# The third gate and up chunk of an FFN in seven half products, and the token sums one unit sooner

## The edit

Two numbers are changed. The third gate and up chunk (number 2, counted from 0) becomes one of the half-product kind, and the last two token steps move from behind units 8 and 9 to behind units 7 and 8.

```diff
-    FIRST = 3
+    FIRST = 2
...
-        plan += [(ffn, s) for s in ffn.STEPS if (v == (10, 15, 17, 18, 19)[s[1]] if s[0] == "last" else u == at[s[0]] + ((3, 4, 6, 8, 9)[s[1]] if s[0] == "turned" else 0))]
+        plan += [(ffn, s) for s in ffn.STEPS if (v == (10, 15, 17, 18, 19)[s[1]] if s[0] == "last" else u == at[s[0]] + ((3, 4, 6, 7, 8)[s[1]] if s[0] == "turned" else 0))]
```

## The computation

```
h = _rmsnorm(x, p['g_pre_ffn']) * (1.0 + sc2) + sh2
f = (jax.nn.silu(h @ p['w_ffn_gate']) * (h @ p['w_ffn_up'])) @ p['w_ffn_down']
x = x + g2 * _rmsnorm(f, p['g_post_ffn'])
```

## Where the time went without the edit

| what | value |
|---|---|
| median of 3 runs | 1724.87 us (1724.69 to 1725.22) |
| profiled execution, its own time | 1723.55 us |
| its span, first to last instruction | 1721.4 us |
| PE busy | 1679.3 us, 98% of the span |
| DVE busy | 1012.9 us, 59% |
| ACT busy | 639.9 us, 37% |
| mean granted clock of PE | 0.993 of full speed |

### One profiled run, no edit

One profiled execution on the slowest core, in us unless ns is written; L12 is line 12 of the kernel. 1 busy time (PEld: TensorE's weight loads), 2 busy tenths in 40 slices (PEclk: granted clock), 3 DMA queues, 4 the chain that ended last, 5 costly groups with the idle time before them and its releaser, 6 DMA issues.

```text
span 1721.4 us, 29185 instructions
## 1 busy us (share of the span) xinstructions
PE 1679.3 (98%) x11296; PEld 1543.0 (90%) x11296; DVE 1012.9 (59%) x1860; ACT 639.9 (37%) x1306; POOL 86.4 (5%) x160
## 2 busy tenths in 40 slices
PE   6999999999999999999999999999999999999997
PEld 4879899887999997899998899999999999999996
DVE  3745357564655654444434434455567788878886
ACT  5523333335333331333333343232443343343342
POOL 0000000000222220000000000000010000000001
PEclk8999999999999999999999999999999999999998
DMA  9862243575434345835546755445331232233224
GB/s 344 309 222 85 96 132 114 157 225 179 154 132 142 126 139 191 278 113 161 184 139 207 250 192 190 158 156 168 100 122 49 74 87 85 83 90 95 77 74 159
DMA packets 237752, 259.79 MB, mean 151 GB/s; under 512 B 14791, under 2 KB 212871, under 8 KB 235568
## 3 DMA queue, kind: packets, MB, share of 16 engines
q1 hardware_dynamic: 213550, 228.88, 41.7%
q10 hardware_dynamic: 24066, 29.06, 4.8%
HBM read 196.73 MB, written 61.17 MB: 150 GB/s over the span
## 4 chain that ended last, share of the span: by engine, by line
PE 60%; issue 29%; PEld 3%; DMA 2%; DVE 2%; SPq 1%; ACT 1%; POOLq 0%; POOL 0%; DVEq 0%; ACTq 0%; PEldq 0%
PE pj_acc L478 10%; PE pj_acc L479 10%; PE pj_acc L480 10%; PE pj_acc L490 5%; PE pj_acc L492 5%; PE pj_acc L491 5%; PE mx L1942 2%; PE mx L1452 1%; PEld pj_acc L480 1%; PEld pj_acc L478 1%; PEld pj_acc L479 1%; DMA pj_raw<-in_w_in 1%; PE mx L2430 1%; DMA hd_w<-in_w_ada 1%; PE mx L2421 1%
## 5 line engine op out<-in xcount | busy, mean ns | idle before, releaser
L478 PE MATMUL pj_acc<-pj_act_hi,pj_lo 128*128 128x320 f32 x1176 | 378.6, 322 | 2.1 <-DVE pj_lo L397 1.0
L480 PE MATMUL pj_acc<-pj_act_hi,pj_hi 128*128 128x320 f32 x1176 | 363.3, 309 | 0.0
L479 PE MATMUL pj_acc<-pj_act_lo,pj_hi 128*128 128x320 f32 x1176 | 363.1, 309 | 0.0
L478 PEld LDWEIGHTS pj_acc<-pj_act_hi,pj_lo 128*128 128x128 f32 x1176 | 220.9, 188 | 23.3 <-issue 19.9
L479 PEld LDWEIGHTS pj_acc<-pj_act_lo,pj_hi 128*128 128x128 f32 x1176 | 221.1, 188 | 3.8 <-issue 3.3
L480 PEld LDWEIGHTS pj_acc<-pj_act_hi,pj_hi 128*128 128x128 f32 x1176 | 220.8, 188 | 0.0
L397 DVE TENSOR_TENSOR pj_lo<-pj_raw,pj_hi 128x1024 fp32r<-128x1024 f32 (+1 forms) x136 | 165.6, 1221 | 84.9 <-ACT pj_hi L388 81.1
L490 PE MATMUL pj_acc<-pj_lo,pj_act_hi 128*128 128x256 f32 (+1 forms) x560 | 190.4, 340 | 3.2 <-DVE pj_lo L397 2.6
L492 PE MATMUL pj_acc<-pj_hi,pj_act_hi 128*128 128x256 f32 (+1 forms) x560 | 184.4, 329 | 0.0
L491 PE MATMUL pj_acc<-pj_hi,pj_act_lo 128*128 128x256 f32 (+1 forms) x560 | 184.0, 329 | 0.0
L388 ACT ACTIVATE pj_hi<-pj_raw 128x1024 fp32r<-128x1024 f32 (+1 forms) x136 | 141.7, 1052 | 37.3 <-PE pj_acc L480 30.4
(11 more groups left out here) (437 smaller groups left out, 3236.8 us busy)
## 6 DMA issues: line engine op xcount, KB each, us to landing
pj_raw<-in_w_in SPq DMA_DIRECT2D x50, 1024.0 KB, 5.7
ar_w<-in_w_ada SPq DMA_DIRECT2D x16, 1024.0 KB, 7.4
pj_raw<-in_w_ffn_gate SPq DMA_DIRECT2D x22, 512.0 KB, 4.0
pj_raw<-in_w_ffn_up SPq DMA_DIRECT2D x22, 512.0 KB, 5.4
pj_raw<-in_w_ffn_down SPq DMA_DIRECT2D x11, 1024.0 KB, 5.0
hd_w<-in_w_ada SPq DMA_DIRECT2D x16, 512.0 KB, 11.8
pm<-pj_tm_out ACTq DMA_DIRECT2D x30, 256.0 KB, 2.0
pt<-pj_cm_out ACTq DMA_DIRECT2D x48, 160.0 KB, 1.8
```

The costliest lines, as they stand in the source:

```text
L478: nc.tensor.matmul(out, lo[:, k, col], ahi[:, k, tok], start=(k == 0), stop=False)
L479: nc.tensor.matmul(out, hi[:, k, col], alo[:, k, tok], start=False, stop=False)
L480: last = nc.tensor.matmul(out, hi[:, k, col], ahi[:, k, tok], start=False, stop=(k == KT - 1))
```

## Timing with the edit

Run time stayed within half a per cent, up by 0.27%.

| | before | changed | changed, once more |
|---|---|---|---|
| median of the timed runs, us | 1724.80 (9 runs) | 1729.90 (9 runs) | 1729.56 (8 runs; before 1724.59, 24 runs) |
| ratio to before, 95% interval | 1 | 1.0027 [1.0018, 1.0036] | 1.0029 [1.0019, 1.0040] |
| profiled execution: time, span, us | 1723.55, 1721.4 | 1728.21, 1726.2 | span 1726.4 |
| granted clock, mean of the span | 0.993 | 0.991 | 0.992 |

The ratio stands for 4.7 us [3.1, 6.2]; the medians lie 5.1 us apart. The prediction was 1728.1 us, a range of 1725.6 to 1730.2.

The account below looks back on a forecast made before the run. PE, working with hardly a stop, was taken to bound the kernel. Savings of 1.76 and 1.24 us against new waits gave 1.86 us later; with 1.4 for the clock, 3.26 us on the median: 1728.1 us, range 1725.6 to 1730.2.

Parts of the forecast that it names:

- PE's saving: Third chunk: seven half products make 84 matmuls instead of 96, twelve fewer at 0.147 us, 1.76 us less.
- The old wait: Start of the third chunk: PE's wait for the weights' low parts and the slow restart go, 1.24 us less.
- Half product 1: Third chunk: PE waits 0.63 us for the bank that unit 7's late product reads, plus 0.10 us restart.
- Half product 3: Third chunk: PE waits 4.04 us for the tokens' last low part, late in DVE's queue, plus 0.10 us restart.
- The sum without the clock: At the down product's start: savings and waits together make it 1.86 us later than before.
- The clock: Around the 4.0 us gap: PE's clock falls to 1.2 GHz for a stretch, costing 1.4 us, bounds 0 and 2.9.
- One place later … PE would wait longer.: Third chunk: with the fourth token step one place later, the last difference comes behind blocks 4 to 6; no size given.
- Half product 6 holds by 0.4 us: End of the third chunk: DVE's sum frees the needed bank at about 1322.9, PE comes at 1323.35, so no wait.
- No wait in chunks left alone: Outside the third chunk: a wait appearing in chunks that were left alone would prove the forecast wrong.
- the long low stretch: Rival: the low clock lasts long or begins after PE's restart, 1.86 + 2.9 = 4.76 us later, 1729.6; chance 0.14.
- that the additions hide: Rival: DVE's added work is done before PE wants it, only savings of 3.0 us remain, 1721.9; chance 0.06.
- that the clock stays high: Rival: the wait comes but PE's clock does not fall, 1.86 us later, 1726.7; chance 0.14.

Follow-up runs that it names:

- run 4: The changed kernel with the last two token steps both behind unit 8 instead of 7 and 8; ratio to before 1.0029.
- run 2: The changed kernel with 24 more matmuls into a bank nobody reads, behind half product 2, filling PE's wait; ratio to before 1.0010.
- run 5: The changed kernel with earlier token steps, two tables: behind units 3, 4, 5, 7, 7, ratio to before 1.0001; behind 3, 3, 4, 7, 7, ratio 0.9995.
- run 3: The changed kernel with 12 more matmuls into an unread bank behind half product 2; one execution only, fourth chunk 1.92 us later than before.
- the steps alone: The kernel before with only the last two token steps moved to behind units 7 and 8, third chunk left plain; ratio to before 0.9997.
- the fourth chunk's blocks later: The changed kernel with token steps 3, 3, 4, 7, 7, down's second block one unit later, fourth chunk's blocks 0 to 3 later; ratio to before 0.9990.

## Looking back

### Why the prediction was right, and where not

- **PE's saving, −1.76 us.** Right: 84 matmuls at a spacing of 0.147 us.
- **The old wait, −1.24 us.** Right: half product 0 starts 0.15 us behind the last plain matmul.
- **Half product 1, +0.73 us.** Right: from 0 to 1 PE takes 2.48 us instead of 1.76.
- **Half product 3, +4.14 us.** Right: from number 2 to number 3 PE takes 5.89 us, 4.13 more than 1.76. DVE's list was right instruction by instruction: its last low part starts at 1316.86 where 1316.46 was forecast, and FFN began 0.36 us later in that execution.
- **The sum without the clock, +1.86 us.** Measured with PE kept busy: 1.97.
- **The clock, +1.4 us.** This is the term that was mis-sized. It measured 2.18 us in one execution and 1.54 in another, within the bounds of 0 and 2.9. The row of 3.4 us fitted the second; in the first the stretch was of the long kind and two of its 6.8 us lay in the wait. "By the first gap it would start about where PE restarts" was right for the second alone. That the clock falls at all was read from one execution: the same gap of 2.44 us left it high in three of the thirteen profiles, and where it fell there the stretch cost some 1.7 us, near the 1.55 of the working (last section). The Trainium skill (TensorE: Matmul & The Clock Gate, section "Wait — 56ns, not 53.3ns?") gives N ÷ 1.2 GHz for the spacing at the lower level, an estimated 0.267 us for 320 columns; the trace agrees with 0.267.
- **"One place later … PE would wait longer."** Wrong: 4.06 us against 3.97 (run 4). I had added DVE's instructions up to the last difference, not up to the last low part, whose sum doesn't change.
- **Half product 6 holds by 0.4 us.** Right here, and only behind the long wait: with the clock high (run 2) 0.6 us are left; with PE on time it lacks 1.4 us (run 5).
- **No wait in chunks left alone.** Wrong in the letter: 0.63 us late. It took the place of 0.60 us before, so it changes no sum. That the two are alike is luck.
- **The total.** 1.86 + 1.4 = 3.26 us forecast, 4.15 and 3.53 in the two traces, 4.7 and 5.0 by the ratios, whose intervals hold both traces' numbers; why the timed runs lie above the traces stays open. The median of 1729.9 is above the forecast's own range, on the side of the long low stretch.

The rivals: that the additions hide fell with PE's 3.97 us; that the clock stays high fell with both profiles. The long low stretch came in one of them, at a lower price than its 2.9 us.

### What to carry to other kernels

When a change takes work from the engine that bounds and gives it to one that runs a queue in written order, list that queue from the last common instruction to the part that the bounding engine wants: such a list gave the wait to 0.1 us. Order the queue by when each part is wanted, and go on until the next wait has no successor, since here it moved from the tokens' low part to a bank, to a copy, and then away. A wait of some us on TensorE can cost more than itself, and that second price differs from execution to execution; a range for it is better than a value.

### What the hardware showed

**When the clock falls.** The gap of 2.44 us of the earlier trace rows lies ahead of the FFN, so all thirteen profiles have it, in the same code. In ten the clock fell 0.1 to 1.5 us after PE's restart and stayed low for 3.4 us. In three it stayed high: the steps alone, PE kept busy, and the fourth chunk's blocks later. The first of these, with the clock of the 5 us behind the gap:

```profile
432.74 0.39 PE L490 MATMUL pj_acc<-pj_lo,pj_act_hi 128*128 128x256 f32 x1 [2.44 <-DVE pj_lo L397]
```

```profile
432.74:437.74 5.00, 5.00 (x43) 5.00 (x44) 2.58 (x4) 3.19 (x5) 0.72 (x2) 1.00 0.81 247
```

The length of a gap thus doesn't decide alone. From that restart to FFN's first matmul the three take 844.7 to 845.0 us, the ten 846.3 to 847.0, so that a stretch of 3.4 us cost some 1.7 us there. The gaps of 3.97, 3.97 and 4.06 us in the third chunk lowered the clock each time; it fell 2.0 us before the restart, 0.65 us and 1.1 us after it, and stayed low for 6.8, 3.4 and 3.4 us. The same kernel with the same gap showed the first two. The 1.24 us of the earlier trace rows left it high, and so did 2.21 us in the one execution of run 3.

**Pauses of DVE.** Now and then DVE pauses for 0.43 to 0.49 us with no releaser. Before, two of them came at 1347.88 and 1413.73:

```profile
1347.88 0.69 DVE L431 TENSOR_TENSOR pj_lo<-pj_raw,pj_hi 128x512 fp32r<-128x512 f32 x1 [0.43 <-issue]
...
1413.73 0.69 DVE L3043 TENSOR_TENSOR pj_raw<-pj_raw 128x512 f32<-128x512 f32 x1 [0.45 <-issue]
```

After the change they came at 1597.97 and 1663.26, again 65 us apart, at the same two instructions in both of its profiles. With eight more instructions on DVE the earlier one moved 5 instructions ahead, to a sum at 1590.76. They go with the place in the instruction stream, then, and a change that adds or takes away DVE instructions moves them to where they cost PE something or nothing. The Trainium skill (Runtime: NRT & Kernel Launch, section "Instruction fetch mechanics") says that engines fetch instructions in blocks and that crossing from one to the next is mostly hidden. That these pauses are such crossings fits the traces, but they don't show it. DMA queue 14 brings instructions, in pieces of about 8 KB by its line in the page after the change (packets, MB, share):

```profile
q14 instruction: 48, 0.39, 0.1%
```

In the thirteen profiles there are 25 such pauses from 1300 us on, and behind each of them a transfer of this queue begins 0.6 to 2.6 us after the pause's end, though only ten or eleven begin in those 430 us. The traces don't say which engine a transfer is for, and most transfers come without a pause.
